# First weight chunk in two halves, feed-forward chunks that wait for their own tiles, a value tail of one chunk, and splits reordered at three joints

## What was changed

Five edits. The first chunk is loaded, cast and subtracted in two halves, and its first half comes between the third and the fourth tile of the first norm. In both feed-forward layers each chunk of the second product waits for its own two tiles, not for all 22. The tail of the value stage covers one chunk, not two. At the joint before the query projection one VectorE split goes behind the norm. At the joint into the first feed-forward layer one split goes ahead of a square on ScalarE and ahead of the wait for the squares on VectorE; in both feed-forward layers the first scaled copy goes ahead of its split.

```diff
 # SyncE
-            for c in range(RAW):
-                sp.dma_start(raw[:, c, :], stream[c]).then_inc(raw_in[c % RAW], 16)
+            sp.dma_start(raw[:, 0, 0:CW // 2], stream[0][:, 0:CW // 2]).then_inc(first_in, 16)
+            sp.dma_start(raw[:, 0, CW // 2:], stream[0][:, CW // 2:]).then_inc(raw_in[0], 16)
+            sp.dma_start(raw[:, 1, :], stream[1]).then_inc(raw_in[1], 16)
 # ScalarE
-            normed(0, UN["qkd"])
-            split(0, 0)
+            normed(0, UN["qkd"], range(0, 3))
+            act.wait_ge(first_in, 16)
+            act.copy(wh[:, 0, 0:CW // 2], raw[:, 0, 0:CW // 2]).then_inc(first_high, 1)
+            normed(0, UN["qkd"], range(3, KD))
+            act.wait_ge(raw_in[0], 16)
+            act.copy(wh[:, 0, CW // 2:], raw[:, 0, CW // 2:]).then_inc(w_high, 1)
+            split(1, 1)
             act.wait_ge(x_in[1], 16)
-            split(1, 1)
             square(resid_of(1), junk, 1)
...
+                C, U = CH[gu], UN[gu]
                 if stage == "pv":
+                    ahead(C - 1)
                     act.wait_ge(t_ok, 2)
                     square(y_again[:, 1, :], junk_again, 3, ROOT / 32.0)
-                C, U = CH[gu], UN[gu]
-                ahead(C - 1)
+                else:
+                    ahead(C - 1)
 # VectorE
-            normed(0, UN["qkd"])
-            low(0, 0)
+            normed(0, UN["qkd"], range(0, 3))
+            v.wait_ge(first_high, 1)
+            v.tensor_tensor(wl[:, 0, 0:CW // 2], raw[:, 0, 0:CW // 2], wh[:, 0, 0:CW // 2].bitcast(F32),
+                            ALU.subtract).then_inc(first_low, 1)
+            normed(0, UN["qkd"], range(3, KD))
+            v.wait_ge(w_high, 1)
+            v.tensor_tensor(wl[:, 0, CW // 2:], raw[:, 0, CW // 2:], wh[:, 0, CW // 2:].bitcast(F32),
+                            ALU.subtract).then_inc(w_low, 1)
             low(1, 1)
...
-            for c in range(CH["out"], CH["out"] + 3):
+            for c in range(CH["out"], CH["out"] + 2):
                 ahead(c)
...
             normed(1, UN["wq"])
+            ahead(CH["out"] + 2)
             ahead(CH["out"] + 3)
...
                 v.engine_nop().then_inc(wb_used, 1)
+                ahead(CH["gu1"] - 1)
                 squares(4)
...
-                ahead(C - 1)
+                if stage != "pv":
+                    ahead(C - 1)
 
                 def hidden(c, cmod, u, umod, n, b, dst):
-                    ahead_at(c, cmod)
-                    if isinstance(n, int) and n == nf:
+                    first = isinstance(n, int) and n == nf
+                    if first:
                         scale_row()
+                    else:
+                        ahead_at(c, cmod)
                     v.wait_ge(c_done, c + 1)
                     scaled(fg[:, b, :, :], umod % 2).then_inc(u_free, 1)
+                    if first:
+                        ahead_at(c, cmod)
 # TensorE
             def acc_tail(c, cmod, halves, beside=None):
-                pe.wait_ge(w_low, c + 2)
+                many = len(halves)
+                pe.wait_ge(w_low, c + many)
...
-            for j in range(8):
-                unit_chunk(j, j, j, j, fresh=j == 0)
-                if j == 0:
-                    scale_row()
+            pe.wait_ge(first_low, 1)
+            pe.wait_ge(u_free, 1)
+            unit_tile(0, 0, 0, fresh=True)
+            pe.wait_ge(w_low, 1)
+            unit_tile(0, 0, 1).then_inc(c_done, 1)
+            scale_row()
+            for j in range(1, 8):
+                unit_chunk(j, j, j, j)
...
-            for j in range(2):
+            for j in range(3):
                 value_step(15, j)
             pe.wait_ge(a_l, 64)
-            acc_tail(CV + 62, CV + 62, [(ah[:, j, :, :], al[:, j, :, :]) for j in range(2)],
+            acc_tail(CV + 63, CV + 63, [(ah[:, 1, :, :], al[:, 1, :, :])],
                      beside=lambda: turn_resid("pv", UN["gu1"], tts=(0,)))
...
+                for k in range(9):
+                    pe.wait_ge(f_l, nf + 2 * k + 2)
+                    acc_chunk(CH[dn] + k, CH[dn] + k, fh, fl, 2 * k, k == 0, False)
                 pe.wait_ge(f_l, nf + FT)
-                for k in range(9):
-                    acc_chunk(CH[dn] + k, CH[dn] + k, fh, fl, 2 * k, k == 0, False)
                 acc_tail(CH[dn] + 9, CH[dn] + 9, [(fh[:, k:k + 2], fl[:, k:k + 2]) for k in (18, 20)])
```

More of the change, by code:

```diff
@@ L270, in build_program @@
         raw_in = [sem(f"raw_in{k}") for k in range(RAW)]
+        first_in = sem("first_in")
+        first_high = sem("first_high")
+        first_low = sem("first_low")
         w_high = sem("w_high")
@@ L595, in square_acc, with normed @@
                 square(acc[:, 3, :], scratch, 2)
-            def normed(w, u):
-                for k in range(KD):
+            def normed(w, u, ks=range(KD)):
+                for k in ks:
                     act.wait_ge(n_ps, nn[0] + in_bank(k))
@@ L602, in normed @@
                                    scale=wcol[:, w, k:k + 1]).then_inc(n_high, 1)
-                nn[0] += KD
+                if KD - 1 in ks:
+                    nn[0] += KD
             def resid_of(tt):
@@ L1719, in part @@
                                         (wh[:, slot, o:o + 512], wl[:, slot, o:o + 512]),
-                                        False, j == 1 and k == 1)
+                                        False, j == many - 1 and k == 1)
                     return ins
@@ L1727, in acc_tail @@
                     beside()
-                part(1, 1).then_inc(c_done, 2)
+                part(1, 1).then_inc(c_done, many)
             turn_normed(resid, UN["qkd"], [(x_in[0], 16), (x_in[1], 16), (x_in[1], 16)])
-            for j in range(8):
-                unit_chunk(j, j, j, j, fresh=j == 0)
-                if j == 0:
-                    scale_row()
+            pe.wait_ge(first_low, 1)
[6 more added lines that the diff above has]
+                unit_chunk(j, j, j, j)
             for k in range(4):
```

## The computation

```python
# block 1
xn = rmsnorm(h, norm1_w)
qd, kd, vd, qc, kc, vc, gd, gc = split(xn @ w_in)
merged = sigmoid(gd + b) * (diff_attention(qd, kd, vd) @ w_branch_diff) \
       + sigmoid(gc + b) * (chunk_attention(qc, kc, vc) @ w_branch_chunk)
h = h + merged @ w_out
h = h + peer(rmsnorm(h, norm2_w))     # scores over 16384 experts; hidden = x @ u, gelu, gate, @ v
x = rmsnorm(h, final_norm_w)
# block 2
x = x + 0.5 * rms_norm(swiglu(rms_norm(x, g1), w_gu, w_down), g2)
x = x + rms_norm(hybrid_mixer(rms_norm(x, g3)), g4)
x = x + 0.5 * rms_norm(swiglu(rms_norm(x, g5), w_gu2, w_down2), g6)
```

## The kernel as it stood

| what | value |
| --- | --- |
| median of 3 runs | 1572.4 us (1566.5 to 1578.38) |
| the profiled execution: its time, its span | 1576.1 us, 1574.5 us |
| granted TensorE clock, mean | 0.974 |
| TensorE busy | 1505.5 us (96%) |
| VectorE busy | 1123.0 us (71%) |
| ScalarE busy | 729.9 us (46%) |
| one chunk: load from issue to landing, cast, subtraction | 4.9 us, 1.911 us, 2.374 us |

### One profiled run, no edit

How to read it: one execution, slowest core, us unless ns; L and a number is a source line. 1 busy time by engine, 2 the same in 40 slices (tenths; PEclk the granted TensorE clock), 3 DMA queues, 4 the chain that set the end, 5 groups by cost and what they waited for, 6 DMA issues and landing times. The chain is left out here.

```text
span 1574.5 us, 27643 instructions
## 1 busy us (share of the span) xinstructions
PE 1505.5 (96%) x10710; PEld 1379.9 (88%) x10710; DVE 1123.0 (71%) x1598; ACT 729.9 (46%) x843; POOL 281.1 (18%) x307
## 2 busy tenths in 40 slices
PE   7999999999999999999999999999999997799998
PEld 6988997999999999997888888779997795599976
DVE  5557666799999899647666767757774675677743
ACT  4356653545455544444444444444443447254432
POOL 1100000000000111235556556610000100000000
PEclk9999999999999999999999999999999995899999
DMA  7643334476666877787878778854555350245542
GB/s 258 216 161 134 134 134 165 167 249 231 234 232 206 282 257 265 250 313 269 289 283 297 286 277 297 276 179 176 210 192 185 142 193 26 94 159 202 202 173 78
DMA packets 56467, 329.67 MB, mean 209 GB/s; under 512 B 7520, under 2 KB 7568, under 8 KB 24896
## 3 DMA queue, kind: packets, MB, share of 16 engines
q1 hardware_dynamic: 36000, 259.01, 46.3%
q0 software_dynamic: 20384, 69.47, 12.9%
HBM read 294.90 MB, written 33.55 MB: 209 GB/s over the span
## 5 line engine op out<-in xcount | busy, mean ns | idle before, releaser
L901 DVE TENSOR_TENSOR wl<-raw,wh 128x2048 fp32r<-128x2048 f32 x245 | 581.0, 2374 | 302.7 <-ACT wh L539 301.2
L539 ACT CAST wh<-raw 128x2048 fp32r<-128x2048 f32 x245 | 467.3, 1911 | 398.4 <-DMA raw<-in_wstream 305.7
L1657 PE MATMUL ub<-xh,wh 128*128 128x256 f32 x2216 | 624.2, 282 | 9.7 <-DVE wl L901 6.1
L1658 PE MATMUL ub<-xl,wh 128*128 128x256 f32 x2216 | 617.0, 278 | 0.0
L1659 PE MATMUL ub<-xh,wl 128*128 128x256 f32 x2216 | 617.0, 278 | 0.0
L1657 PEld LDWEIGHTS ub<-xh,wh 128*128 128x128 f32 x2216 | 419.8, 189 | 16.7 <-DVE wl L901 7.1
L1659 PEld LDWEIGHTS ub<-xh,wl 128*128 128x128 f32 x2216 | 420.1, 190 | 0.0
L1658 PEld LDWEIGHTS ub<-xl,wh 128*128 128x128 f32 x2216 | 419.5, 189 | 0.1
L1657 PE MATMUL acc<-wh,ah 128*128 128x512 f32 x512 | 201.1, 393 | 6.0 <-DVE al L1363 5.7
L1658 PE MATMUL acc<-wl,ah 128*128 128x512 f32 x512 | 200.0, 391 | 0.0
L1659 PE MATMUL acc<-wh,al 128*128 128x512 f32 x512 | 199.9, 391 | 0.0
(11 more groups left out here) (331 smaller groups left out, 1608.9 us busy)
## 6 DMA issues: line engine op xcount, KB each, us to landing
raw<-in_wstream SPq DMA_DIRECT2D x245, 1024.0 KB, 4.9
gates<-gst POOLq DMA_DIRECT2D x16, 1024.0 KB, 15.4
gl_in<-gates POOLq DMA_DIRECT2D x64, 256.0 KB, 5.2
hidden<-hid POOLq DMA_DIRECT2D x60, 256.0 KB, 4.8
hid<-hidden POOLq DMA_DIRECT2D x60, 256.0 KB, 5.1
resid<-in_x SPq DMA_DIRECT2D x2, 512.0 KB, 4.2
rb<-in_rel POOLq DMA_DIRECT2D x1, 1024.0 KB, 6.9
wb<-in_ffn_post_g POOLq DMA_DIRECT2D x2, 512.0 KB, 3.8
```

The costliest lines, as they stand in the source:

```text
L539: act.copy(wh[:, slot, :], raw[:, slot % RAW, :]).then_inc(w_high, 1)
L901: v.tensor_tensor(wl[:, slot, :], raw[:, slot % RAW, :], wh[:, slot, :].bitcast(F32), ALU.subtract).then_inc(w_low, 1)
L1657: pe.matmul(dst, sh, mh, start=first, stop=False)
L1658: pe.matmul(dst, sh, ml, start=False, stop=False)
```

## Forecast, written ahead of the run

TensorE, busy for 96% of the span, was taken as the bound, so only its waits could be won: 5.4 + 3.0 + 1.1 + 0.9 + 0.5 = 10.9 us, giving 1561.5 us, range 1556 to 1568 us.

## Measured

Run time stayed within half a per cent, down by 0.46%.

The change made the kernel a little faster: 1563.93 us against 1571.86 us (medians of 15 runs each), a ratio of 0.9954 with a 95% interval of 0.994 to 0.9968, which is 7.2 us with an interval of 5.0 to 9.4 us. The forecast was 1561.5 us, 10.9 us less.

The account below looks back on a forecast made before the run.

Parts of the forecast that it names:

- Feed-forward: Second feed-forward product: each chunk waits only for its own two tiles, long written, so both 2.7 us waits go, 5.4 us.
- Value tail: End of the value stage: a chunk of about 5.2 us fills TensorE's 3.1 us wait for the last gated tile's copy, 3.0 us.
- Gate joint: Joint into the first feed-forward layer: TensorE's 2.8 us wait for scaled copies behind two splits shrinks, counted as 1.1 us.
- wait on the scales: Joint into the first feed-forward layer: the early split overruns the wait for the squares, putting the scales about 1.5 us later.
- Query joint: Before the query projection: without the 2.29 us split ahead of the first residual add, statistics start earlier; estimated 0.9 us won.
- its way to end slower: Two delayed splits at the joints each starve TensorE by one load, cast and split cycle: 18.4 us lost, 1580 us.
- Start: First chunks: the 6.1 us wait shrinks by about 3.7, but a copy behind a split holds the fourth chunk; 0.5 us won.

## Review

### Why the prediction came near, and where it failed

The time was inside the range (1556 to 1568 us), and the direction was right, but the sum was 10.9 us against 7.2 us measured (5.0 to 9.4). The main cause of the gain is that the second feed-forward product no longer waits for all 22 tiles: with that edit alone the kernel took 1564.26 us, 7.7 us less (5.0 to 10.5), and TensorE's two waits of 2.7 us are gone from the trace. With the value tail of one chunk beside it the kernel took 1561.35 us, 9.8 us less (6.6 to 12.9). The start and the three joints, which were to add 2.5 us, gained nothing: without the other two edits they made the kernel slower by 0.2 to 8.0 us.

- Feed-forward (each chunk of the second product waits for its own two tiles), 5.4 us forecast: right in mechanism, and too small. The full wait disappeared in both layers, and no wait on the weights replaced it. The sum left out that a wait can also cost the clock: after one of the two, TensorE did 9 matmuls in 3 us at a granted clock of 0.50, and 15 in the same place without the wait. That product took 61.35 us before and 59.63 us without the wait, so the edit is worth about 7.1 us by the traces.
- Value tail (one chunk, not two), 3.0 us: right in mechanism. The last gated tile waits for the chunk before the tail; a chunk of work, 5.4 us long, now fills that time. The old wait was 3.14 us in the trace that the forecast read, and 1.49 and 2.48 us in two other traces of the same code. Here too the clock was left out: behind the waits of 3.14 and 2.48 us TensorE did 8 and 7 matmuls in 3 us at a granted clock of 0.50, where 15 are done at 1.00. By the length of the last eight chunks the tail is worth 1.9 to 4.9 us.
- Gate joint (one split moved into the wait for the squares ahead of the first feed-forward layer, and the first copy put ahead of its split), 1.1 us: right. From the transposes of the last half row (1059.62 us before, 1049.72 us after) to the first matmul of the second product, 127.49 us became 123.71 us; less the 2.68 us of the feed-forward wait, 1.1 us. Without that wait this way took 124.65 to 124.81 us in the three traces with the old joint and 123.66 to 123.87 us in four with the new one; the fifth, with 127.73 us, had a slower TensorE throughout (below). The 1.2 us wait on the scales that was foreseen came, and the waits on the copies shrank from 2.8 to 0.6 us. The same copy was put ahead of its split in the second feed-forward layer too; the forecast gave that nothing, and TensorE waited for no such copy there before or after.
- Query joint (one split moved from in front of the first residual add to behind the norm), 0.9 us won: this step failed. The transposes did come 0.8 us sooner, in the means of four traces each, but the moved split frees a raw buffer, and 13.8 us later means that the next load starts 13.8 us later. ScalarE stands for that load with the copies of the queries behind it, and the way from the transposes to the key scores grew by 1.7 us (27.92 to 28.67 us with the split in front, 29.63 to 30.26 us with it behind), a net loss of 0.9 us in the means. With the split back in front of the add the way from the transposes to the key scores was 28.01 us, against 29.86 us, and the kernel took 1562.26 us, the same as the whole change within the interval. The forecast had named this starvation as its way to end slower, at 9.2 us for a joint, but gave it no place in the sum. The Trainium skill states in "TensorE: Matmul & The Clock Gate", section "Architectural detail: the array is 16× 32×32, not 1× 128×128", that ScalarE and VectorE take their instructions strictly in order; the trace agrees, with a 0.58 us copy right behind a cast that had stood 6.47 us for its load.
- Start (the first chunk in two halves), 0.5 us won: this step failed too, in size and place. TensorE's first matmul with weights came 2.9 us sooner, but the third chunk then stood 1.98 us for a copy on VectorE that is queued behind a split, where the forecast saw the fourth. The first value projection, the work behind the first eight chunks, began at 62.70 us against 61.94 us. That loss is no rule: with the old start it began at 61.94, 61.96 and 62.78 us in three traces, with the new one at 62.70, 62.64 and 61.39 us. So the new start is worth about nothing.

What ate the start, in three windows of the trace of the whole change (busy us of PE, PEld, DVE, ACT and POOL with their instructions, then PEclk, DMA share and GB/s; the first window is the wait, the second what followed it):

```profile
25.20:27.20 2.00, 0.02 (x1) 0.05 (x1) 1.83 (x2) 0.00 (x0) 1.69 (x4) 1.00 0.71 295
28.50:31.50 3.00, 3.00 (x16) 3.00 (x16) 0.85 (x1) 1.90 (x1) 0.00 (x0) 0.50 0.88 247
32.00:35.00 3.00, 3.00 (x28) 3.00 (x27) 1.54 (x2) 0.77 (x1) 0.00 (x0) 1.00 1.05 420
```

16 matmuls in 3 us at half the clock, and 28 at the full one: behind the wait of 1.98 us about 1.3 us more were lost in those 3 us (12 of the 28 matmuls that 3 us hold). In the run with the start and the joints alone a wait of 2.38 us in the same place had no such half clock behind it. Beside that, two chunks done earlier let GpSimd's 1 MB table load start at 27.68 instead of 30.12 us, into the loads of the weights, and it took 9.0 us instead of 6.9 (8.3 to 9.0 us in three traces with the new start, 6.9 to 8.5 us in three with the old). That the wait for the copy and the table together hold the start is shown, in one trace of each, by taking both away: with the copy ahead of the split and the table loaded after eight chunks, the value projection began at 59.25 us, 3.5 us sooner than in the whole change, and the kernel took 1559.37 us, which is not clearly less than the whole change; with the copy first alone it began at 66.85 us. The table late alone was not run.

The parts by the traces, 7.1 + (1.9 to 4.9) + 1.1 - 0.9 + about 0, give 9.2 to 12.2 us. Only their low end touches the measured interval (5.0 to 9.4). For the feed-forward edit and the tail alone the parts, 9.0 to 12.0 us, fit the 9.8 us measured (6.6 to 12.9). What stays open is thus the start and the joints: the run with these alone was 4.1 us slower (0.2 to 8.0), while the traces place 0.9 us of loss at the query joint, 1.1 us of gain at the gate joint and nothing at the start. The forecast came as near as it did partly by luck, since the cost of the clock that it left out of its two largest terms made up for some of what the start and the joints did not give.

### What to carry to other kernels

A wait in TensorE's list that ends in nothing but an order (a wait for all tiles, where the consumer reads two) was the safest gain here, since removing it put no other instruction in a new place. Before moving an instruction behind others, ask what it frees: a split that hands back one of two load buffers sets the start of the next load, and a later load stops everything queued behind its cast. Some waits of 2 to 3 us cost more here than their length, and some did not, so the worth of an edit is better read from the length of the stage than from the wait alone. An earlier start was worth only what the next wait let through, and it also set off the load that was tied to "two chunks done".

### What the runs showed of the hardware

A subtraction on VectorE that reads two tiles took 4.21 us beside a GpSimd multiplication of 5.38 us, and 2.29 us alone. The Trainium skill states in "GPSIMD Engine Reference", section "1. Specifications", that GpSimd shares its SBUF interfaces with VectorE and contends with VectorE instructions of two SBUF inputs; the trace agrees. Which of the two is held up differs: in the whole change a subtraction that began 0.63 us ahead of the same multiplication took its 2.29 us, and the multiplication took 6.91 us.

TensorE's pace at a granted clock of 1.00 is not the same in every execution, nor in two stages of one. The same stage, the first product of the first feed-forward layer, in the whole change (window, busy us and instructions of PE, PEld, DVE, ACT and POOL, PEclk, DMA share, GB/s):

```profile
1100.00:1120.00 20.00, 20.00 (x179) 20.00 (x178) 15.33 (x21) 8.99 (x8) 0.00 (x0) 1.00 0.60 202
```

and in the run with the copy first and the table late:

```profile
1100.00:1120.00 20.00, 20.00 (x172) 20.00 (x171) 15.34 (x21) 8.98 (x8) 0.00 (x0) 1.00 0.58 210
```

and, in the run with the query split put back, the same place in the first layer and then the second layer:

```profile
1100.00:1120.00 20.00, 20.00 (x179) 20.00 (x178) 15.72 (x19) 8.16 (x8) 0.00 (x0) 1.00 0.56 206
1420.00:1440.00 20.00, 20.00 (x172) 20.00 (x171) 15.57 (x20) 8.70 (x8) 0.00 (x0) 1.00 0.60 210
```

179 against 172 matmuls in 20 us, without a wait or a drop of the granted clock. In the run with the copy first and the table late the first product of the first layer was about 4 us longer for it. Of the 16 feed-forward layers in the eight traces 12 had the faster pace (113 ns a matmul) and 4 the slower (118 ns), with nothing in between. All 4 are among the 10 layers of kernels with the new joints, and none among the 6 with the old ones. So few traces do not show that the joints bring the slower pace, but it is a candidate for the loss that stays open above; the cause of the pace was not tried. It can explain a part of why runs of one kernel here spread over 13 us, and it is a reason not to compare the spans of two single traces at this size.
